# Bias rows on strips of 32 partitions, weights in 16 KB runs, rows in chunk order

## The diff under test

A matmul of the bias reads three partitions, 32g to 32g+2, with a column of ones, in place of 96 partitions with a picking column. The bias rows go once to DRAM, in the order in which experts use them, and SyncE's queue brings six pieces (three rows of 512 bfloat16 each) per expert into one of two buffers. The up biases use strips 0 and 1; the gate biases of the next expert (strips 0 and 1) and the down biases of this one (strips 2 and 3) are issued together, ahead of the gate unit. Each partition's part of a weight unit is now one run of 16 KB in DRAM; before it was four runs of 4 KB. To match, the norm's rows and the activations are written with the columns of each half permuted, p*4+k to k*128+p. GpSimd's picking column is gone.

```diff
         def unit_src(at, u):
-            k = (u % 2) * KU
             whole = weight[u][0].rearrange("e d n -> (e d n)")
-            return whole[bass.ds(at, D * D)].rearrange("(k p n) -> p k n", p=P, n=D)[:, k:k + KU, :]
+            return whole[bass.ds(at, D * D)].rearrange("(h p kn) -> h p kn", h=2, p=P)[u % 2]
+        def natural(rows):
+            return rows.rearrange("t (p k) -> t p k", k=KU)
+        def by_chunk(rows):
+            return rows.rearrange("t (k p) -> t p k", k=KU)
+        def bias_strip(g, q, kind):
+            return bias_use[32 * g:32 * g + 3, q, kind, :]
...
+            sp.wait_ge(parts_set, 1)
+            for q in range(3):
+                own = bias_parts[q * NE:(q + 1) * NE, :].rearrange("e (k h n) -> e k h n", k=3, h=2)
+                sp.dma_start(bias_rows[0:NE, 0:2, q, :], own[:, 0, :, :]).then_inc(bias_stored, 16)
...
+            def load_bias(at, q):
+                flat = bias_rows.rearrange("t g i n -> (t g i n)")[bass.ds(at, TURN)].rearrange(
+                    "(g i n) -> g i n", g=6, i=3)
+                for g in range(2):
+                    sp.dma_start(bias_strip(g, q, 1), flat[4 + g]).then_inc(up_in[q], 16)
+                for g in range(4):
+                    sp.dma_start(bias_strip(g, q, 0), flat[g]).then_inc(gate_down_in[q], 16)
...
-            def stage_bias(e, j):
-                g.tensor_copy(bias_row[:, j % 2, :], part_of[:, bass.ds(e, 1)].to_broadcast([3 * NE, CAP])
-                              ).then_inc(bias_set, 1)
...
+                if then_set is h_rows_set:
+                    for c in (slice(0, COLS), slice(COLS, D)):
+                        v.scalar_tensor_tensor(out=by_chunk(dst[:, c]), in0=natural(src[:, c]),
+                                               scalar=rstd[0:n, t:t + 1], in1=natural(weight[:, c]), op0=ALU.mult,
+                                               op1=ALU.mult).then_inc(then_set, 1)
...
-                            v.tensor_scalar(act_t[:, c], bank[2 + h][0:CAP, :], LIMIT + 1.0, 1.0 - LIMIT, ALU.min,
-                                            ALU.max).then_inc(up_capped, 1)
+                            v.tensor_scalar(by_chunk(act_t[:, c]), natural(bank[2 + h][0:CAP, :]), LIMIT + 1.0,
+                                            1.0 - LIMIT, ALU.min, ALU.max).then_inc(up_capped, 1)
...
-                            v.scalar_tensor_tensor(out=act_t[:, c], in0=glu_t[:, c], scalar=GLU_LIMIT,
-                                                   in1=act_t[:, c], op0=ALU.min, op1=ALU.mult).then_inc(act_set, 1)
+                            v.scalar_tensor_tensor(out=by_chunk(act_t[:, c]), in0=natural(glu_t[:, c]),
+                                                   scalar=GLU_LIMIT, in1=by_chunk(act_t[:, c]), op0=ALU.min,
+                                                   op1=ALU.mult).then_inc(act_set, 1)
...
-            def bias(q, kind, first_bank):
-                for h in range(2):
-                    c = kind * D + h * COLS
-                    mm(bank[first_bank + h][0:CAP, :], bias_row[:, q, :], bias_parts[:, c:c + COLS], start=True, stop=False)
+            def bias(q, kind, strips, first_bank):
+                for h, g in enumerate(strips):
+                    rows = slice(32 * g, 32 * g + 3)
+                    mm(bank[first_bank + h][0:CAP, :], ones[rows, 0:CAP], bias_use[rows, q, kind, :], start=True,
+                       stop=False)
...
-                        bias(j % 2, 1, 2)
+                        pe.wait_ge(up_in[j % 2], r * (16 * NE) + b * (16 * UNROLL) + (32 * (j // 2) + 32))
+                        bias(j % 2, 1, (0, 1), 2)
                         unit(UP_0, T, 0, own, 2)
...
-                        bias((j + 1) % 2, 0, 0)
+                        pe.wait_ge(place_set, I + 1)
+                        pe.wait_ge(gate_down_in[j % 2], r * (32 * NE + 32 * (j % 2)) + b * (32 * UNROLL)
+                                   + (64 * (j // 2) + 64 + 32 * (j % 2)))
+                        bias(j % 2, 0, (0, 1), 0)
+                        bias(j % 2, 0, (2, 3), 4)
                         unit(GATE_0, T + 2, 2, other, 0, (0,))
                         act_transpose(0)
                         unit(GATE_0, T + 2, 2, other, 0, (1,))
                         act_transpose(1)
-                        pe.wait_ge(place_set, I + 1)
-                        bias(j % 2, 2, 4)
```

More of the change, by code:

```diff
@@ L92, in build @@
         sums = nc.dram_tensor("sums", (SEQ + CAP, D), F32).ap()
+        bias_rows = nc.dram_tensor("bias_rows", (NE + 1, 6, 3, COLS), BF16).ap()
         ring = []
@@ L182, in build @@
         unseen = sb("unseen", [P, 2, KEYS], BF16)
-        pace = sb("pace", [1, 2 * UNROLL + 3])
+        pace = sb("pace", [1, 2 * UNROLL + 2])
         spare_act = sb("spare_act", [P, 1])
@@ L222, in build @@
         rounds_i = sb("rounds_i", [P, 1], I32)
-        bias_parts = sb("bias_parts", [3 * NE, 3 * D], BF16)
-        part_of = sb("part_of", [3 * NE, NE + 1], BF16)
-        bias_row = sb("bias_row", [3 * NE, 2, CAP], BF16)
+        bias_parts = lent("bias_parts", [3 * NE, 3 * D], BF16)
+        bias_use = sb("bias_use", [P, 3 * D], BF16)[:, 0:2 * D].rearrange("p (b s n) -> p b s n", b=2, s=2)
         minus_from = sb("minus_from", [3 * NE, 2])
@@ L266, in build @@
         gathered = [sem(f"gathered{i}") for i in range(2)]
-        x_T, xh_set, xl_set, bias_set = sem("x_T"), sem("xh_set"), sem("xl_set"), sem("bias_set")
+        x_T, xh_set, xl_set, bias_stored = sem("x_T"), sem("xh_set"), sem("xl_set"), sem("bias_stored")
+        gate_down_in = [sem(f"gate_down_in{i}") for i in range(2)]
+        up_in = [sem(f"up_in{i}") for i in range(2)]
         high_set, low_set, high_used, unit_done = (
@@ L271, in build @@
         act_T, act_high_set, act_low_set = sem("act_T"), sem("act_high_set"), sem("act_low_set")
-        y_scaled = sem("y_scaled")
+        y_scaled, paced = sem("y_scaled"), sem("paced")
         g_ffn_in, h_rows_set = sem("g_ffn_in"), sem("h_rows_set")
@@ L289, in unit_src @@
         def unit_src(at, u):
-            k = (u % 2) * KU
             whole = weight[u][0].rearrange("e d n -> (e d n)")
-            return whole[bass.ds(at, D * D)].rearrange("(k p n) -> p k n", p=P, n=D)[:, k:k + KU, :]
+            return whole[bass.ds(at, D * D)].rearrange("(h p kn) -> h p kn", h=2, p=P)[u % 2]
         def unit_tile(u):
-            return ring[ring_of[u]][:].rearrange("p (k n) -> p k n", k=KU)
+            return ring[ring_of[u]][:]
         def half_unit(ap, p):
             return ap[:, p * (KC // 2) * COLS:(p + 1) * (KC // 2) * COLS]
+        def bias_strip(g, q, kind):
+            return bias_use[32 * g:32 * g + 3, q, kind, :]
         def turn(r, e, pos):
@@ L351, in _, with load_first_bias, load_bias_at @@
                 load(0, u)
+            sp.wait_ge(parts_set, 1)
+            for q in range(3):
+                own = bias_parts[q * NE:(q + 1) * NE, :].rearrange("e (k h n) -> e k h n", k=3, h=2)
+                sp.dma_start(bias_rows[0:NE, 0:2, q, :], own[:, 0, :, :]).then_inc(bias_stored, 16)
+                sp.dma_start(bias_rows[NE:NE + 1, 0:2, q, :], own[0:1, 0, :, :]).then_inc(bias_stored, 16)
+                sp.dma_start(bias_rows[1:NE + 1, 2:4, q, :], own[:, 2, :, :]).then_inc(bias_stored, 16)
+                sp.dma_start(bias_rows[1:NE + 1, 4:6, q, :], own[:, 1, :, :]).then_inc(bias_stored, 16)
             sp.wait_ge(mixed, NT)
             load(0, DOWN_1)
+            sp.wait_ge(bias_stored, 16 * 12)
+            bias_at = sp.alloc_register("bias_start")
+            TURN = 6 * 3 * COLS
+            def load_bias(at, q):
[5 more added lines that the diff above has]
+                    sp.dma_start(bias_strip(g, q, 0), flat[g]).then_inc(gate_down_in[q], 16)
+            def load_first_bias():
+                for g in range(2):
+                    sp.dma_start(bias_strip(g, 1, 0), bias_rows[0, g]).then_inc(gate_down_in[1], 16)
+                load_bias(TURN, 0)
+            def load_bias_at(e, q):
+                sp.reg_mul(bias_at, e, TURN)
+                load_bias(sp.snap(bias_at, min_val=0, max_val=(NE - 2) * TURN) + 2 * TURN, q)
+            load_first_bias()
             sp.wait_ge(rounds_set, 1)
@@ L360, in _ @@
                     load(D * D, u)
[L361 to L365, removed]
+                with sp.Fori(0, NE // 2 - 1) as two:
+                    for i in range(2):
+                        e = two * 2 + i
+                        for pos, (u, ahead) in enumerate(((UP_0, 1), (UP_1, 1), (GATE_0, 2), (DOWN_0, 1), (DOWN_1, 1),
+                                                          (GATE_1, 2))):
+                            sp.wait_ge(unit_done, turn(r, e, pos) + 1)
+                            load_at(e + ahead, u)
+                            if pos == 0:
+                                load_bias_at(e, (i + 1) % 2)
                 for pos, u in enumerate((UP_0, UP_1, GATE_0, DOWN_0, DOWN_1, GATE_1)):
@@ L369, in _ @@
```

(50 more changed lines are left out.)

## The program it belongs to

```python
def expert_block(args):
    toks, e = args
    xb = h_pad[toks]
    gate = jnp.minimum(xb @ w_gate[e] + b_gate[e], SWIGLU_LIMIT)
    up = jnp.clip(xb @ w_up[e] + b_up[e], -SWIGLU_LIMIT, SWIGLU_LIMIT)
    glu = gate * jax.nn.sigmoid(SWIGLU_ALPHA * gate)
    return ((up + 1.0) * glu) @ w_down[e] + b_down[e]
# h + sum over a token's four experts of its gate times expert_block, then a last norm
```

## The kernel as it stood

| what | value |
|---|---|
| time, median of 3 | 1418.68 us (1416.64 to 1419.08) |
| profiled execution: its own time / span | 1418.45 / 1416.7 us |
| TensorE busy, whole span | 1362.3 us (96%) |
| VectorE / ScalarE / GpSimd busy | 1161.4 / 897.7 / 313.8 us |
| chain that ended last: TensorE's share | 94% |
| granted TensorE clock, mean, and at 1300 to 1400 us | 0.976, 1.00 |
| expert stage at 1300 to 1350 us: TensorE busy, DMA share, rate | 50.00 of 50.00 us, 1.01, 372 GB/s |
| idle of ScalarE before the weight copies (L567) | 0.0 us over 388 copies |
| idle of VectorE before the low parts (L789), ended by ScalarE | 106.2 us over 388 |
| bias matmuls (L1157) | 194, busy 58.4 us |
| GpSimd's picking column (L467) | 33, busy 63.4 us |
| one expert, VectorE: L926 and L930, 512 columns each | 0.68 and 0.69 us; the first L930 runs 732.98 to 733.67 us |
| same expert, TensorE: transposes of those columns | begin at 734.58 us |

### Its profile

One profiled execution on the slowest core, in us unless ns is written; L12 is line 12 of the kernel. 1 busy time (PEld: TensorE's weight loads), 2 busy tenths in 40 slices (PEclk: granted clock), 3 DMA queues, 4 the chain that ended last, 5 costly groups with the idle time before them and its releaser, 6 DMA issues.

```text
span 1416.7 us, 18286 instructions
## 1 busy us (share of the span) xinstructions
PE 1362.3 (96%) x6513; PEld 901.1 (64%) x6513; DVE 1161.4 (82%) x1112; ACT 897.7 (63%) x816; POOL 313.8 (22%) x201
## 2 busy tenths in 40 slices
PE   6999995999999999999999999999999999999995
PEld 5887444666666666666666666666666666666663
DVE  5766127788888888888888888888888888888885
ACT  4133104577777777777777777777777777777774
POOL 2900001122212221222122212221222122212220
PEclk9899995999999999999999999999999999999998
DMA  8002814999999999999999999999999999999984
GB/s 266 1 1 88 342 39 158 343 370 370 367 370 370 370 371 371 372 370 370 371 367 368 370 364 372 368 363 376 367 373 370 371 366 368 375 368 371 369 290 140
DMA packets 119713, 451.84 MB, mean 319 GB/s; under 512 B 6077, under 2 KB 7770, under 8 KB 119690
## 3 DMA queue, kind: packets, MB, share of 16 engines
q1 hardware_dynamic: 109738, 423.72, 79.6%
q0 software_dynamic: 6464, 21.96, 6.4%
q10 hardware_dynamic: 3488, 5.85, 1.3%
HBM read 434.41 MB, written 17.10 MB: 319 GB/s over the span
## 4 chain that ended last, share of the span: by engine, by line
PE 94%; DMA 3%; DVE 1%; ACT 1%; issue 1%; SPq 0%; ACTq 0%; POOL 0%; POOLq 0%; DVEq 0%
PE bank L1170 50%; PE bank L1176 25%; PE bank L1098 4%; PE bank L972 3%; PE bank L1157 3%; PE bank L999 3%; PE bank L992 3%; DMA ring<-in_w_in 1%; DMA wout<-in_w_out 1%; PE bank L1038 1%; PE bank L1046 0%; PE bank L1037 0%; PE bank L1047 0%; DMA sums<-y_both,to_row 0%; ACT high_of L567 0%
## 5 line engine op out<-in xcount | busy, mean ns | idle before, releaser
L789 DVE TENSOR_TENSOR ring_low<-ring,high_of 128x2048 fp32r<-128x2048 f32 x388 | 870.5, 2292 | 106.2 <-ACT high_of L567 106.2
L567 ACT ACTIVATE high_of<-ring 128x2048 fp32r<-128x2048 f32 x388 | 713.2, 1911 | 0.0
L1170 PE MATMUL bank<-high_of,x_split 128*80 128x512 f32 x2080 | 537.8, 400 | 0.0
L1170 PEld LDWEIGHTS bank<-high_of,x_split 128*80 128x80 f32 x2080 | 303.9, 149 | 161.7 <-issue 1.5
L1176 PE MATMUL bank<-ring_low,x_split 128*80 128x512 f32 x1040 | 283.3, 394 | 0.0
L455 POOL TENSOR_TENSOR pace<-steps 1x1 f32<-1x1 f32 x67 | 78.4, 1170 | 879.8 <-ACT y_both L635 569.8
L1170 PE MATMUL bank<-high_of,act_split 128*80 128x512 f32 x1024 | 262.7, 398 | 0.0
L1176 PEld LDWEIGHTS bank<-ring_low,x_split 128*80 128x80 f32 x1040 | 153.8, 148 | 87.0 <-issue 0.4
L1170 PEld LDWEIGHTS bank<-high_of,act_split 128*80 128x80 f32 x1024 | 151.4, 148 | 84.7
L635 ACT ACTIVATE y_both<-bank,gate_c 80x512 f32<-80x512 f32 x64 | 40.3, 680 | 213.1 <-PE bank L1176 213.1
L1176 PE MATMUL bank<-ring_low,act_split 128*80 128x512 f32 x512 | 139.2, 394 | 0.0
(11 more groups left out here) (187 smaller groups left out, 840.4 us busy)
## 6 DMA issues: line engine op xcount, KB each, us to landing
ring<-in_w_gate SPq DMA_DIRECT2D x66, 2048.0 KB, 9.3
ring<-in_w_up SPq DMA_DIRECT2D x64, 2048.0 KB, 9.3
ring<-in_w_down SPq DMA_DIRECT2D x64, 2048.0 KB, 8.7
ring<-in_w_in SPq DMA_DIRECT2D x2, 2048.0 KB, 16.8
wout<-in_w_out SPq DMA_DIRECT2D x2, 2048.0 KB, 13.7
hx<-in_x SPq DMA_DIRECT2D x4, 512.0 KB, 4.4
sums<-hx ACTq DMA_DIRECT2D x1, 2048.0 KB, 8.8
normed_rows<-work ACTq DMA_DIRECT2D x1, 2048.0 KB, 11.9
```

The lines of the kernel that those rows point to most:

```text
L567: s.activation(half_unit(high_of[buffer], p), half_unit(ring[ring_of[u]], p), ACT.Copy).then_inc(high_set, 1)
L789: v.tensor_tensor(half_unit(ring_low[at], p), half_unit(ring[at], p), half_unit(high_of[buffer], p), ALU.subtract).then_inc(low_set, 1)
L1170: mm(bank[first_bank + h][0:CAP, :], x[:, k0 + k, :], wh[:, k, h * COLS:(h + 1) * COLS], start=False, stop=False)
```

## Timing with the edit

Change in run time: -0.28%.

| what | before | after |
|---|---|---|
| time, median of 20 | 1418.84 us | 1414.32 us |
| ratio, 95% interval | | 0.9972 (0.9965 to 0.9979) |
| span of the profiled execution | 1416.7 us | 1411.5 us |
| VectorE busy | 1161.4 us | 1211.4 us |
| DMA packets, whole span | 119713 | 47113 |

The account below looks back on a forecast made before the run. TensorE was taken to bound the expert stage. From 1418.7 us, 8 us saved on biases and 1 us added at the start gave close to 1411; it predicted 1410 us, between 1393 and 1421.

Parts of the forecast that it names:

- TensorE bounds the expert stage: Expert stage: matmuls follow one another every 0.23 us without an idle stretch; ScalarE waits 0.0 us for weights.
- longer weight runs only add slack: Weight transfers: longer runs add only slack, as ScalarE never waits for weights (0.0 us).
- GpSimd's copy of the picking column: GpSimd in the expert stage: removing this copy only adds slack; no time saved.
- three pairs at 0.45 us each: Bias matmuls on TensorE: three pairs cost 1.35 us per expert, 43 us over 32 experts.
- 0.25 us saved per expert: Biases on strips: 1.1 us in place of 1.35 per expert, 8 us saved in all.
- the two groups without their changes: Bias groups on two and four strips: overlapping, about 0.28 and 0.34 us, 0.62 in all.
- each change between array and strips: TensorE around bias groups: 0.10 to 0.16 us each; four per expert give back 0.4 to 0.6 us.
- The step that failed: VectorE's strided activation writes: strongest way to slower, products 0.9 us early; slower by over 0.2% had chance 0.20.
- a doubling of VectorE's two operations: VectorE's activation writes: if doubled from 0.68 us, each expert waits about 0.5 us, 16 in all: 1427 us.
- the missing half: Total gain: 8 us forecast from the biases on strips, with some 1 us at the start going against it.
- 1 us for split norm rows and bias transfers: Kernel start: split norm rows and bias transfers add some 1 us.

Follow-up runs that it names:

- the layout half alone: Kernel before with 16 KB weight runs, norm rows and activation writes as in the change, biases untouched: 1424.39 us, ratio 1.0043.

## Review

### Why the prediction was half right

**The bottleneck.** That TensorE bounds the expert stage and that longer weight runs only add slack held. ScalarE waited 0.0 us for weights before and after; with 16 KB runs and plain activation writes the kernel took 1408.5 us, with 4 KB runs 1408.0. The packets fell from 93710 to 30580 between 300 and 1300 us without any effect on the time. That GpSimd's copy of the picking column is worth nothing was not tested alone, as it went with the old bias; TensorE's timeline leaves no room for more than the bias itself, as follows.

**The bias.** Forecast: three pairs at 0.45 us each become one group of two and one of four on strips, strips overlap, and going into and out of strip work costs something; 0.25 us saved per expert. Measured with the layout left as before: experts went from 35.83 to 35.53 us, 0.30 us, or 9.2 us over the 31 periods from the first expert's down unit to the last one's (35.56 us and 0.27 in the changed kernel, whose strided writes cost the ordinary expert 0.03; on the kernel before, the layout half alone left it at 35.83). A group costs 0.51 us with its way in and out, for two matmuls or four; 2 x 0.51 against 3 x 0.45 is 0.33, near the 0.30 that the periods show. The overlap of strips is shown by putting all biases on one strip: the group of four then takes 0.99 us to the next start in place of 0.35, and the kernel takes 1436.9 us. That the gain is in the group of four is shown by issuing the down pair separately: 36.05 us per expert and 1430.0 us, slower than before.

That 0.25 came so near is in part luck. The prediction priced the two groups without their changes at 0.28 and 0.34 us, given without a working, and they took 0.34 and 0.35; it estimated each change between array and strips at 0.10 to 0.16 us, and they took 0.09 on the way in and 0.07 on the way out. The two errors go opposite ways. The Trainium skill (TensorEngine Tiling (Array Packing), Tiling Modes) says that different tiles can execute in parallel and that changing the tiling mode drains the engine. This case's traces agree that strips overlap (four matmuls 0.35 us, two 0.34) and that a change costs time (0.09 and 0.07 us); that this time is a drain they don't show.

**The step that failed** is the one on VectorE. The prediction had no term for the strided activation writes in its sum; it put them down as a risk only: the product is ready 0.9 us before TensorE's transposes need it, so only a doubling of VectorE's two operations would matter, and then in each expert. The two operations slowed to 1.07 and 1.10 us from 0.68 and 0.69, no doubling, so the first half's product is ready about 0.8 us later. In an ordinary expert that fits: the product is still 0.25 us ahead. But the 0.9 us was read from an ordinary expert. Every fourth expert begins with ScalarE's table load of 1.28 us, which makes the parts that VectorE waits for late; there the product had been ready only 0.10 us ahead. That expert now waits 0.58 us and takes 36.20 us, 0.64 more than its neighbours.

Seven of the eight experts with a table load wait so; in the first expert of all the product is 0.27 us ahead. The strided writes gave back 5.3 us in the 31 periods, 4.6 in those seven experts and the rest as 0.03 in each other one. This is the **main cause of the missing half**: over the 31 periods 9.2 us were gained by the bias and 5.3 given back by the strided writes, which leaves the 3.9 us between the periods before and after (1110.8 and 1106.8); the time fell by 4.5 us (3.0 to 5.0 by the interval).

It is shown from both sides. With the activation writes put back to natural order the kernel took 1408.5 us and every expert 35.53 to 35.56; with the strided writes kept but no table load in the loop it took 1408.9 us and every expert 35.54 to 35.58. And the layout half alone, on the kernel before, cost 6.0 us (ratio 1.0043, 1.0028 to 1.0059), with nothing gained for it. With the bias on strips alone the kernel took 1408.0 us, 11.4 us under the kernel before as measured beside it. The profiled executions of the two differ by 10.5 us: 9.2 in the periods, 1.1 ahead of the first down matmul and 0.2 behind the last. The 1.1 is within what the start scatters by, as shown below, and the rest of the 11.4 wasn't followed.

The Trainium skill (SBUF — State Buffer, Door 1: The DMA port swizzle) says that SBUF is accessed in lines of 16 bytes, at full rate while at least two accesses fall into a line, so that fp32 may stride by up to 4 elements for free. The writes here stride by 128 elements, 512 bytes, and take 1.07 in place of 0.68 us: the trace agrees that such a stride is charged. How the cost depends on the stride no run here shows.

**The start.** The prediction added 1 us for split norm rows and bias transfers (its sum, 1418.7 - 8 + 1, gives 1411.7 us, where it forecast 1410). The split rows did take longer, 8 operations of 1.10 us in place of 4 of 1.29, but the first down matmul came at 271.1 us, not later than the 272.4 of before. Over the profiles of the five kernels with this same start it came at 271.1 to 273.3 us, so an effect of 1 us either way is not to be read from them.

### What to carry to other kernels

Small matmuls with few contraction rows gain on separate strips only if enough of them are issued together to pay for the way in and out; here, with 512 columns, two did not pay (0.51 us against 0.45) and four did (0.51 in place of two pairs at 0.45 each). A layout chosen for longer transfer runs is not free if someone must permute the rows for it: look first whether anything waits for the transfers. And read slack at its smallest, over every expert of an unrolled loop's body, not at a typical place; a table load once in four experts had left 0.10 us of 0.9.

### What the runs showed of the hardware

- VectorE, 80 x 512 fp32, output columns 512 bytes apart: 1.07 us with only the write strided (input in PSUM, read in order), 1.10 us with write and one input strided; 0.68 and 0.69 us in order. On 128 x 512 with only the write strided the norm's product took 1.10 us. With a strided input beside the strided output the operation took only 0.03 us longer.
- Bias matmuls of 3 rows and 512 columns on four different strips and four PSUM banks: 0.35 us from the first start to the next full-array start; 0.34 us for two. On one strip 0.55 us for two and 0.99 for four.
- Entering and leaving strips cost 0.09 and 0.07 us, with matmuls of 512 columns on either side.
- ScalarE's table load took 1.28 us, and the next activation began 1.29 us after its start.
